# Gate and up products of the first feed-forward by Strassen's seven products, in an encoder step on eight cores

## The chip, the cores and the metric

The program runs on all 8 cores of one Trainium2 chip, each core working on its own copy of the data that it needs. A core has TensorE (PE, its weight loads are PEld), VectorE (DVE), ScalarE (ACT), GpSimd (POOL), the queue of SyncE (SP), and 16 DMA engines. The metric is the device time of the slowest core in microseconds (us). There are 1024 prompt frames and 16 sample frames per core. A core computes the first feed-forward and the keys and values for all 1040 of its columns (the prompt up to its own 128 frames, padded at the front, and its sample stream), and everything behind that for its own 144.

## The reference, cut to what matters

```python
def swiglu_ffn(x, g, w_gate, w_up, w_down):
    h = rmsnorm(x, g)
    return (jax.nn.silu(h @ w_gate) * (h @ w_up)) @ w_down
...
def trunk_layer(x, lp, mem_k, mem_v, a_k_cache, a_v_cache, conv_prev, s0):
    x = x + 0.5 * swiglu_ffn(x, lp['ffn1_norm'], lp['ffn1_w_gate'], lp['ffn1_w_up'], lp['ffn1_w_down'])
    mix, new_k, new_v, new_conv, new_s = token_mixers(rmsnorm(x, lp['mix_norm']), lp, a_k_cache, a_v_cache, conv_prev, s0)
    x = x + mix
    x = x + cross_attention(x, lp['xattn_norm'], lp['xattn_wq'], lp['xattn_wo'], mem_k, mem_v)
    x = x + 0.5 * swiglu_ffn(x, lp['ffn2_norm'], lp['ffn2_w_gate'], lp['ffn2_w_up'], lp['ffn2_w_down'])
    return x, new_k, new_v, new_conv, new_s
```

The model width is 1024, the feed-forward's inner width 2816, all in fp32. The change lies in the first line of `trunk_layer`.

## The kernel before

Activations lie with the features on the 128 partitions: `x1` is 128 x 8 chunks x 1040 columns. The columns are worked in 4 blocks (`NBLK`) of 260 (`BLK`). An fp32 product of the first feed-forward and of the key and value projections is made of three passes (`three_passes`, line 296): each factor is split in an upper part of type fp32r and the rest, and upper x upper, upper weight x lower activation and lower weight x upper activation are summed in one PSUM bank. So a product over 8 chunks is 24 matmuls of 260 columns.

**Weights.** `weights_sync` (SP) loads units of 128 x 1024 in two raw buffers, `weights_split` (POOL) makes `w_hi` (line 334) and `w_lo` (line 337) of each, in three places. A place is free when the products that read it are done (`unit_done`).

**First feed-forward.** It runs in 11 turns (`TURNS`). A turn has 6 units: gate and up of two inner chunks of 128, and their two down units. PE makes for each of the four gate and up units a product per block (16 products of 24 matmuls), then the 32 down products (4 blocks x 8 output chunks) of 6 matmuls each. Products take the PSUM banks in a ring of 6 (`RING`), and `released` waits for the reader of the product six before. ScalarE makes `gate` by Silu from PSUM (line 496). VectorE makes `hid` and `h_hi` as up x gate (lines 505 and 506), `h_lo` = `hid` - `h_hi` (line 509), and adds the down products to `x1` (line 546).

**First norm.** `FirstNorm` and `Norm`: ScalarE squares, VectorE sums the 8 chunks (line 206), PE sums over the partitions with a matrix of ones (line 215), ScalarE takes the root (lines 264 and 267), VectorE scales (line 274), ScalarE makes `xh` (line 281), VectorE `xl` (line 287). It begins with two half blocks.

**Behind it.** The projections for keys and values use the same units and split (POOL), then come band attention, the gated delta rule, mixing, cross attention and the second feed-forward, all in plain fp32 products (line 354) with units of 512 KB that SP loads in eight buffers over the same memory.

All order is written out by hand: each engine has its own instruction list, made in the functions below, and each instruction starts when its semaphores allow it and the one before it on its engine is issued. Nothing overtakes within an engine.

## Time and profile before

| | us |
|---|---|
| median of 3 runs | 1584.54 |
| lowest and highest run | 1584.12, 1765.25 |
| the profiled execution: its span on the slowest core | 1583.2 |
| the spans of the 8 cores in it | 1570.6 to 1583.2 |
| PE busy in it | 1492.8 (94%) |
| DVE, ACT, POOL busy in it | 634.1, 228.6, 407.1 |

The profile is one execution on its slowest core. A busy PE is one that has a matmul in flight. Rows of a timeline begin with the start in us from the span's start and the duration in us; the bracket at the end of a row is the idle time in front of it and what ended it. "x8" is the number of instructions in a row. A group of instructions shows its number, the busy time and the mean duration in ns.

### The profile page before, as it was taken

The numbers are of one execution on the slowest core, as the hardware profiler recorded it, in microseconds if no ns is written. First come the engines' busy times: TensorE is split into PE (matmuls) and PEld (weight loads), VectorE is DVE, ScalarE is ACT, GpSimd is POOL, SyncE is SP. The second block draws the span as 40 slices with busy tenths as digits, with TensorE's granted clock in tenths as the row PEclk, the third lists the DMA queues.
The fourth block names the chain that finished last, engine by engine and source line by source line (L and its number), as shares of the span: only waits on it lengthen the run. The fifth ranks groups of instructions, "written<-read, shape, count | busy, mean of one in ns | idle before, by whom it ended". The sixth has DMA issues, their size and how long they took to land.

```text
span 1583.2 us, 27064 instructions; the slowest of 8 cores (1570.6 to 1583.2 us)
## 1 busy us (share of the span) xinstructions
PE 1492.8 (94%) x11893; PEld 1442.1 (91%) x11893; DVE 634.1 (40%) x1248; ACT 228.6 (14%) x482; POOL 407.1 (26%) x215
## 2 busy tenths in 40 slices
PE   2899999999999999999989999799999998889997
PEld 2899999999999999999979997668899998879997
DVE  6762443424344342433495912732336442221001
ACT  2400000000000000000131211353212111121001
POOL 4143434253333425333333551300202000000000
PEclk9999999999999999999999999899999998899999
DMA  6011111111111111111101114924200003946783
GB/s 189 14 53 55 42 53 41 41 54 41 54 50 45 41 41 54 41 54 54 41 27 41 41 67 178 326 82 121 86 6 18 31 1 115 303 154 225 265 270 134
DMA packets 43140, 140.54 MB, mean 89 GB/s; under 512 B 4640, under 2 KB 11872, under 8 KB 41872
## 3 DMA queue, kind: packets, MB, share of 16 engines
q1 hardware_dynamic: 36848, 122.33, 23.7%
q0 software_dynamic: 2096, 11.39, 2.1%
q10 hardware_dynamic: 4080, 5.08, 0.9%
q8 instruction: 95, 1.56, 0.4%
q14 instruction: 21, 0.17, 0.0%
HBM read 133.12 MB, written 5.67 MB: 88 GB/s over the span
## 4 chain that ended last, share of the span: by engine, by line
PE 86%; DVE 7%; DMA 3%; ACT 1%; issue 1%; POOL 1%; DVEq 0%; ACTq 0%
PE psum L296 53%; PE psum L354 13%; PE psum L1416 3%; PE psum L1964 3%; PE psum L1428 2%; DVE tmp L274 2%; PE psum L684 2%; PE psum L582 2%; DVE partial L206 1%; DMA bias<-bias_in 1%; PE psum L1438 1%; DMA plain<-plain_units 1%; POOL bias L713 1%; DMA x<-xt 1%; PE psum L985 1%
## 5 line engine op out<-in xcount | busy, mean ns | idle before, releaser
L334 POOL TENSOR_TENSOR w_hi<-w_raw,zero 128x1024 fp32r<-128x1024 f32 x82 | 157.3, 1918 | 568.0 <-PE psum L296 555.4
L296 PE MATMUL psum<-xh,w_hi 128*128 128x260 f32 (+1 forms) x1728 | 247.9, 286 | 18.9 <-DVE xl L287 17.5
L296 PE MATMUL psum<-xl,w_hi 128*128 128x260 f32 (+1 forms) x1728 | 245.7, 285 | 0.0
L296 PEld LDWEIGHTS psum<-xh,w_hi 128*128 128x128 f32 x1728 | 226.2, 190 | 21.0 <-DVE xl L287 18.9
L296 PE MATMUL psum<-xh,w_lo 128*128 128x260 f32 (+1 forms) x1728 | 244.0, 283 | 0.0
L296 PEld LDWEIGHTS psum<-xl,w_hi 128*128 128x128 f32 x1728 | 225.4, 190 | 0.0
L296 PEld LDWEIGHTS psum<-xh,w_lo 128*128 128x128 f32 x1728 | 223.3, 188 | 0.0
L337 POOL TENSOR_TENSOR w_lo<-w_raw,w_hi 128x1024 fp32r<-128x1024 f32 x82 | 201.1, 2452 | 6.4
L546 DVE SCALAR_TENSOR_TENSOR x<-psum,x 128x260 f32<-128x260 f32 x352 | 145.8, 426 | 81.8 <-PE psum L296 81.8
L505 DVE TENSOR_TENSOR hid<-psum,gate 128x260 f32<-128x260 f32 x88 | 37.7, 429 | 350.7 <-PE psum L296 350.4
L296 PE MATMUL psum<-h_hi,w_hi 128*128 128x260 f32 x704 | 142.4, 284 | 0.6 <-DVE x L546 0.6
L296 PE MATMUL psum<-h_hi,w_lo 128*128 128x260 f32 x704 | 142.1, 283 | 0.0
L296 PE MATMUL psum<-h_lo,w_hi 128*128 128x260 f32 x704 | 141.6, 282 | 0.0
L496 ACT ACTIVATE gate<-psum 128x260 f32<-128x260 f32 x88 | 33.9, 387 | 669.2 <-PE psum L296 668.1
L296 PEld LDWEIGHTS psum<-h_hi,w_hi 128*128 128x128 f32 x704 | 108.9, 189 | 1.0 <-DVE x L546 0.9
L296 PEld LDWEIGHTS psum<-h_lo,w_hi 128*128 128x128 f32 x704 | 108.9, 189 | 0.0
L296 PEld LDWEIGHTS psum<-h_hi,w_lo 128*128 128x128 f32 x704 | 108.1, 188 | 0.0
L354 PE MATMUL psum<-h_f,plain 128*128 128x144 f32 x704 | 89.9, 286 | 1.3 <-DVE h_f L255 1.3
L354 PEld LDWEIGHTS psum<-h_f,plain 128*128 128x128 f32 x704 | 87.8, 190 | 1.5 <-issue 1.5
L509 DVE TENSOR_TENSOR h_lo<-hid,h_hi 128x260 fp32r<-128x260 f32 x88 | 73.0, 829 | 9.1
L354 PE MATMUL psum<-tmp,plain 128*128 128x144 f32 (+1 forms) x448 | 61.4, 297 | 2.8 <-DMA plain<-plain_units 2.7
L354 PEld LDWEIGHTS psum<-tmp,plain 128*128 128x128 f32 x448 | 59.5, 199 | 3.5 <-issue 3.2
(337 smaller groups left out, 1586.4 us busy)
## 6 DMA issues: line engine op xcount, KB each, us to landing
plain<-plain_units SPq DMA_DIRECT2D x142, 512.0 KB, 4.8
w_raw<-units SPq DMA_DIRECT2D x82, 512.0 KB, 3.3
x<-xt SPq DMA_DIRECT2D x4, 1040.0 KB, 11.7
bias<-bias_in POOLq DMA_DIRECT2D x2, 1280.0 KB, 18.5
ka_out<-ka ACTq DMA_DIRECT2D x1, 1312.0 KB, 4.7
mem<-memt POOLq DMA_DIRECT2D x1, 1024.0 KB, 7.9
kc<-kc_in POOLq DMA_DIRECT2D x1, 1024.0 KB, 14.1
vc<-vc_in POOLq DMA_DIRECT2D x1, 1024.0 KB, 19.7
```

The costliest lines, as they stand in the source:

```text
L274: m = dve.scalar_tensor_tensor(out=self.tmp[n % len(self.tmp)][:, c, 0:w], in0=self.x[:, c, self.at(n)], scalar=self.k.gains[:, g:g + 1], ...
L296: mm = pe.matmul(out, wl if part == 2 else wh, xl if part == 1 else xh, start=(part == 0 and i == 0), stop=(part == 2 and i == last))
L334: pool.tensor_tensor(k.w_hi[s][:, :], k.w_raw[u % RAW][:, :], k.zero[:, 0:1].to_broadcast([P, D]), ALU.add)\
L337: pool.tensor_tensor(k.w_lo[s][:, :], k.w_raw[u % RAW][:, :], k.w_hi[s][:, :].bitcast(F32), ALU.subtract)\
L354: mm = pe.matmul(out, k.plain[q % PLAIN][:, (place + c) * P:(place + c + 1) * P], xs(c), start=(c == 0), stop=(c == n - 1))
L496: act.activation(k.gate[:, blk(n)], k.ps[j % RING][:, 0:BLK], ACT.Silu).then_inc(k.gate_made, 1)
L505: dve.tensor_tensor(hid, up, g, ALU.mult).then_inc(k.hid_made, 1)
L509: dve.tensor_tensor(k.h_lo[:, c, blk(n)], hid, k.h_hi[:, c, blk(n)].bitcast(F32), ALU.subtract).then_inc(k.h_ready, 1)
L546: dve.scalar_tensor_tensor(out=x, in0=k.ps[j % RING][:, 0:BLK], scalar=0.5, in1=x, op0=ALU.mult, op1=ALU.add).then_inc(k.x_added, 1)
L582: mm = pe.matmul(bank[:, toks], k.mem[:, c, toks], k.plain[q % PLAIN][:, c * P:(c + 1) * P], start=(c == 0), stop=(c == KD - 1))
L1416: mm = pe.matmul(out, nt[:, j, :], self.halves(x[:, j * n:(j + 1) * n], l)[:, :, 0, :], start=True, stop=True)
L1964: mm = pe.matmul(tail_bank(k, d, 5), k.plain[q % PLAIN][:, d * P:(d + 1) * P], k.hid2[:, i % 2, :], start=(i == 0 and d % 3 == 0), stop=(i ...
```

## The change

The gate and the up unit of one inner chunk form a weight matrix of 2 x 2 quarters: rows gate and up, columns the first and the second half of the 8 feature chunks. Two neighbouring blocks of columns form the other factor, again 2 x 2. Their product takes seven products of quarters instead of eight, after sums of quarters on both sides (the form of Winograd, with the products kept in the order A11, A12, S2, S1, S3, S4, A22). There are 22 such pairs of units (two in a turn), and each meets two sides z = 0, 1, a side being two blocks. One product is 4 chunks x 3 passes = 12 matmuls of 260 columns, a pair 14 products.

- POOL adds weight quarters (`add_weights`, four operations of 128 x 512 a pair) and makes the lower parts, now per half unit (128 x 512). In the first feed-forward ScalarE makes the upper parts (`upper_half`), four halves ahead of PE (`LEAD`). There are 5 slots for half units (`SLOTS`) and 6 raw buffers.
- VectorE adds the products up: `u2` = P1 + S2's, `c22` in two steps, `c12`, and c21 in `u2`; P1 is first copied out of PSUM by ScalarE (`copy_p1`). Then SiLU on ScalarE, `hidden` = the product of gate and up on VectorE, the upper part of it on ScalarE, the lower part on VectorE.
- The down products run by halves of the output chunks and in the block order 1, 3, 0, 2, except in the last turn, and start at a bank of their own. The first product of a turn waits for all of the additions to `x1` of the turn before.
- In the first norm PE sums the squares of all 8 chunks itself; VectorE makes the quarter sums of the activations once (four a side), and splits 7 terms a side.
- x is loaded in halves of blocks, weights in halves of units. The masks of the delta rule are loaded behind the projections (POOL's queue, ahead of mem), all but one, and two waits for them stand in front of the delta rule.
- In the projections POOL still makes both parts, now by half unit, and a sixth slot is used.

```diff
@@ weights
+def upper_half(k, act, w):
+
+    t, r = divmod(w, HALVES_TURN)
+    half_free(k, act, w)
+    if r >= 2 * KINDS:
+        raw_there(k, act, half_raw(w))
+    else:
+        p, j = 2 * t + r // KINDS, r % KINDS
+        if j in (K_A11, K_A12, K_A22):
+            raw_there(k, act, pair_raw(p, {K_A11: 0, K_A12: 1, K_A22: 3}[j]))
+        else:
+            act.wait_ge(k.w_added, 4 * p + {K_S2: 2, K_S1: 2, K_S4: 3, K_S3: 4}[j])
+    act.activation(k.w_hi[PLACES[w]][:, :], half_fp32(k, w)[:, :], ACT.Copy).then_inc(k.half_hi, 1)
...
+def add_weights(k, pool, p):
+
+    w = pair_half(p, K_S2)
+    r11, r12, r21, r22 = (k.w_raw[pair_raw(p, m) % RAWS][:, :] for m in range(4))
+    s1, s2 = k.w_sum[PLACES[w + 1]][:, :], k.w_sum[PLACES[w]][:, :]
+    for m in range(4):
+        raw_there(k, pool, pair_raw(p, m))
+    for v in (w, w + 1):
+        half_free(k, pool, v)
+    pool.tensor_tensor(s1, r21, r22, ALU.add).then_inc(k.w_added, 1)
+    pool.wait_ge(k.w_added, 4 * p + 1)
+    pool.tensor_tensor(s2, s1, r11, ALU.subtract).then_inc(k.w_added, 1)
+    pool.wait_ge(k.w_added, 4 * p + 2)
+    pool.wait_ge(k.half_split, w)
+    pool.tensor_tensor(r12, r12, s2, ALU.subtract).then_inc(k.w_added, 1)
+    pool.tensor_tensor(r21, r11, r21, ALU.subtract).then_inc(k.w_added, 1)
+    pool.wait_ge(k.w_added, 4 * p + 4)
+
+
+def lower_half(k, pool, w):
+
+    pool.wait_ge(k.half_hi, w + 1)
+    pool.tensor_tensor(k.w_lo[PLACES[w]][:, :], half_fp32(k, w)[:, :], k.w_hi[PLACES[w]][:, :].bitcast(F32), ALU.subtract)\
+        .then_inc(k.half_split, 1)
@@ FirstFfn.tensor
+        def product(p, j, z):
+            w = pair_half(p, j)
+            pe.wait_ge(k.half_split, w + 1)
...
+            if j == K_A11:
+                if p and p % 2 == 0:
+                    pe.wait_ge(k.x_added, DOWN * (p // 2 - 1) + DOWN)
+                elif p:
+                    pe.wait_ge(k.gated, gated_no(p - 1, "c11", z))
+            elif j == K_A12:
+                pe.wait_ge(k.gated, gated_no(p, "p1", z))
...
+            s, out = PLACES[w], k.ps[2 * (0, 0, 1, 2, 3, 2, 3)[j] + z][:, 0:BLK]
+            first, last = j not in (K_A12, K_S4, K_A22), KH - 1
+            for part in range(3):
+                for c in range(KH):
...
+            for i, (n, d) in enumerate(down_order(t)):
+                h, cols = d // KH, slice(d % KH * P, d % KH * P + P)
+                pe.wait_ge(k.half_split, down_half(t, 1, h) + 1)
+                pe.wait_ge(k.h_ready, 2 * NBLK * t + NBLK + READY[n])
@@ FirstFfn.scalar
+        for t in range(TURNS):
+            for q in range(2):
+                p = 2 * t + q
+                for j in range(KINDS):
+                    for z in range(SIDES):
+                        if p and j == K_A11:
+                            self.copy_p1(act, p, z)
+                        if p and j == K_A12:
+                            self.gate11(act, p, z)
+                        if j == K_S4:
+                            self.gate12(act, p, z)
+                    if j == K_A22:
+                        for n in READY:
+                            self.upper(act, p, n)
+                    w = pair_half(p, j) + LEAD
+                    if 8 <= w < H_KV and (p or j >= 4):
+                        upper_half(k, act, w)
+            for w in range(down_half(t, 0, 0) + LEAD, down_half(t, 1, 1) + LEAD + 1):
+                if w < H_KV:
+                    upper_half(k, act, w)
@@ FirstFfn.vector
+                if p:
+                    for step in (self.add_u2, self.start_c22, self.add_c22):
+                        for z in range(SIDES):
+                            step(dve, p, z)
+                for z in range(SIDES):
+                    self.add_c12(dve, p, z)
+                for z in range(SIDES):
+                    self.hidden(dve, p, 2 * z + 1)
+                self.add_c21(dve, p, 0)
+                self.hidden(dve, p, 0)
+                self.lower(dve, p, 1)
+                self.lower(dve, p, 3)
+                self.add_c21(dve, p, 1)
+                self.hidden(dve, p, 2)
+                self.lower(dve, p, 0)
+                self.lower(dve, p, 2)
```

How the change moves instructions. First ScalarE, from the last products of the first pair of a turn (the third turn here) to the second pair: `c_170` is the gate of the second block (Silu in place), `w_sum` a sum of weight quarters, `c_171` and `g_169` the hidden blocks, `u_168` the copy of P1.

```order
L763 ACTIVATE c_170<-c_170 128x260 [waits combined] x2
L490 ACTIVATE w_hi_91<-w_sum_103 128x512 [waits w_added,dense_done]
L768 ACTIVATE h_hi<-c_171 128x260 [waits hid_made] x2
L768 ACTIVATE h_hi<-g_169 128x260 [waits hid_made] x2
L490 ACTIVATE w_hi_92<-w_sum_104 128x512 [waits w_added,dense_done]
L751 ACTIVATE u_168<-psum 128x260 [waits hid_made,dense_done] x2
L490 ACTIVATE w_hi_93<-w_raw_85 128x512 [waits w_added,dense_done]
L758 ACTIVATE g_169<-psum 128x260 [waits h_ready,dense_done] x2
```

Before, ScalarE had in all of the turns nothing but `gate` there (one row of 87); now weight halves stand between the hidden blocks and the copies of P1.

Second POOL at the same place: lower parts, then the four sums of the second pair, then lower parts again.

```order
L515 TENSOR_TENSOR w_lo_98<-w_raw_90,w_hi_92 128x512 [waits half_hi]
L502 TENSOR_TENSOR w_sum_106<-w_raw_85,w_raw_86 128x512 [waits weights1_landed,dense_done,weights0_landed,weights5_landed,weights4_landed]
L504 TENSOR_TENSOR w_sum_105<-w_sum_106,w_raw_89 128x512 [waits w_added]
L507 TENSOR_TENSOR w_raw_90<-w_raw_90,w_sum_105 128x512 [waits half_split,w_added]
L508 TENSOR_TENSOR w_raw_85<-w_raw_89,w_raw_85 128x512
L515 TENSOR_TENSOR w_lo_99<-w_sum_105,w_hi_93 128x512 [waits half_hi,w_added]
L515 TENSOR_TENSOR w_lo_100<-w_sum_106,w_hi_94 128x512 [waits half_hi]
```

Before, POOL had two operations of 1024 columns for each unit, `w_hi` and `w_lo`, each behind a semaphore wait; the fourth sum now follows the third without one.

Third VectorE behind a pair: `c_171` is c22, `c_170` c12, `g_169` the gate of the first block.

```order
L865 TENSOR_TENSOR c_170<-psum,u_168 128x260 [waits hid_made,combined,dense_done] x2
L883 TENSOR_TENSOR c_171<-c_171,c_170 128x260 [waits combined,gated] x2
L871 TENSOR_TENSOR u_168<-psum,u_168 128x260 [waits combined,dense_done]
L883 TENSOR_TENSOR g_169<-g_169,u_168 128x260 [waits combined,gated]
L888 TENSOR_TENSOR h_lo<-c_171,h_hi 128x260 [waits gated] x2
L871 TENSOR_TENSOR u_168<-psum,u_168 128x260 [waits combined,dense_done]
L883 TENSOR_TENSOR g_169<-g_169,u_168 128x260 [waits combined,gated]
L888 TENSOR_TENSOR h_lo<-g_169,h_hi 128x260 [waits gated] x2
```

Before, each product of an up unit was followed by three operations, of which one (`h_lo`) had both inputs in SBUF; now eight of a pair's 18 have.

## Rows read from the trace of the kernel before

**Rows 1.** The page: the span, and the chain that ended last by engine and line

```profile
span 1583.2 us, 27064 instructions; the slowest of 8 cores (1570.6 to 1583.2 us)
...
PE 86%; DVE 7%; DMA 3%; ACT 1%; issue 1%; POOL 1%; DVEq 0%; ACTq 0%
PE psum L296 53%; PE psum L354 13%; PE psum L1416 3%; PE psum L1964 3%; PE psum L1428 2%; DVE tmp L274 2%; PE psum L684 2%; PE psum L582 2%; DVE partial L206 1%; DMA bias<-bias_in 1%; PE psum L1438 1%; DMA plain<-plain_units 1%; POOL bias L713 1%; DMA x<-xt 1%; PE psum L985 1%
```

**Rows 2.** Busy time by stretch: PE, PEld, DVE, ACT, POOL, then granted clock, DMA

```profile
500.00:600.00 100.00, 100.00 (x837) 100.00 (x836) 42.44 (x94) 3.48 (x9) 35.29 (x17) 1.00 0.12 38
```

**Rows 3.** Groups by shape, VectorE: busy us, mean ns, idle before

```profile
L546 DVE SCALAR_TENSOR_TENSOR x<-psum,x 128x260 f32<-128x260 f32 x352 | 145.8, 426 | 81.8 <-PE psum L296 81.8
L509 DVE TENSOR_TENSOR h_lo<-hid,h_hi 128x260 fp32r<-128x260 f32 x88 | 73.0, 829 | 9.1
...
L505 DVE TENSOR_TENSOR hid<-psum,gate 128x260 f32<-128x260 f32 x88 | 37.7, 429 | 350.7 <-PE psum L296 350.4 <-ACT gate L496 0.3
...
L287 DVE TENSOR_TENSOR xl<-tmp,xh 128x1040 fp32r<-128x1040 f32 x2 | 2.5, 1235 | 0.0
```

**Rows 4.** The same, POOL

```profile
L713 POOL TENSOR_TENSOR bias<-bias,mask 128x640 f32<-128x640 f32 x8 | 12.0, 1532 | 0.0
...
L1492 POOL TENSOR_TENSOR mt<-nt,masks 128x512 f32<-128x512 f32 x8 | 10.1, 1268 | 120.3 <-DVE nt L1610 120.3
```

**Rows 5.** The same, ScalarE

```profile
L496 ACT ACTIVATE gate<-psum 128x260 f32<-128x260 f32 x88 | 33.9, 387 | 669.2 <-PE psum L296 668.1 <-DVE h_hi L506 1.1
...
L1506 ACT ACTIVATE dt<-dt 128x512 f32<-128x512 f32 x8 | 5.1, 633 | 20.8 <-DVE dt L1588 20.8
...
L267 ACT ACTIVATE rinv<-rinv 128x260 f32<-128x260 f32 x7 | 2.9, 421 | 0.2
```

**Rows 6.** Timeline, all engines, where a gate product ends in the last turn

```profile
766.94 1.12 PE L296 MATMUL psum<-xh,w_hi 128*128 128x260 f32 x8
767.14 0.39 ACT L496 ACTIVATE gate<-psum 128x260 f32<-128x260 f32 x1 [2.49 <-PE psum L296]
767.25 1.89 POOL L334 TENSOR_TENSOR w_hi<-w_raw,zero 128x1024 fp32r<-128x1024 f32 x1 [7.04 <-PE psum L296]
```

**Rows 7.** Lines 509 and 1110: durations in ns, least, median and greatest

```profile
L509 DVE TENSOR_TENSOR h_lo<-hid,h_hi x88: 429/717/1589, 57.8 to 779.5; 128x260 fp32r<-128x260 f32 x88
...
L1110 DVE COPY qz<-qa x2: 193/6260/12328, 1006.1 to 1018.5; 64x64 f32<-64x64 f32 x2
```

**Rows 8.** Timeline of POOL and of VectorE around 434 us

```profile
433.73 1.89 POOL L334 TENSOR_TENSOR w_hi<-w_raw,zero 128x1024 fp32r<-128x1024 f32 x1 [7.12 <-PE psum L296]
435.70 2.47 POOL L337 TENSOR_TENSOR w_lo<-w_raw,w_hi 128x1024 fp32r<-128x1024 f32 x1
...
434.49 1.42 DVE L509 TENSOR_TENSOR h_lo<-hid,h_hi 128x260 fp32r<-128x260 f32 x1
```

**Rows 9.** Timeline, all engines, in the first norm

```profile
16.00 13.47 DVE L274 SCALAR_TENSOR_TENSOR tmp<-x,gains,rinv 128x130 f32<-128x130 f32 x16
...
38.19 3.29 DVE L274 SCALAR_TENSOR_TENSOR tmp<-x,gains,rinv 128x260 f32<-128x260 f32 x8 [1.76 <-ACT rinv L267]
```

**Rows 10.** Timeline of PE around the start of the projections

```profile
804.85 0.70 PE L215 MATMUL psum<-partial,ones 128*128 128x260 f32 x2 [1.59 <-DVE partial L206]
...
806.13 1.11 PE L296 MATMUL psum<-xh,w_hi 128*128 128x260 f32 x8
...
817.51 1.13 PE L296 MATMUL psum<-xh,w_lo 128*128 128x260 f32 x8
821.13 0.71 PE L215 MATMUL psum<-partial,ones 128*128 128x260 f32 x2 [2.50 <-DVE partial L206]
823.37 2.10 PE L296 MATMUL psum<-xh,w_hi 128*128 128x260 f32 x8 [1.53 <-DVE xl L287]
825.26 1.83 PE L296 MATMUL psum<-xl,w_hi 128*128 128x260 f32 x8
826.93 1.12 PE L296 MATMUL psum<-xh,w_lo 128*128 128x260 f32 x8
```

More of the change, by code:

```diff
@@ L186, in wait @@
     def wait(self, eng, signal, n):
-        eng.wait_ge(signal, self.before + n)
+        first = NBLK if any(signal is s for s in self.k.first_too) else 0
+        eng.wait_ge(signal, first + self.before + n)
     def at(self, n):
@@ L2205, in _ @@
             def _(pe):
-                for stage in (first, ffn1, projections, attention, delta, mix, cross, ffn2):
+                for stage in (ffn1, projections, attention, delta, mix, cross, ffn2):
                     stage.tensor(pe)
```

720 lines of the change are left out of this document (492 added, 228 removed).

## The prediction

> **What bounds the kernel now.** I read the chain of work that ended last first: PE holds 86% of it, and line 296, the products of three passes, 53% [rows 1]. Then the busy time by stretch: between 500 and 600 us PE is busy all of the time, runs 837 matmuls of 260 columns, and its clock is granted in full; POOL has 35 us of work, VectorE 42, ScalarE under 4 [rows 2]. So the first feed-forward is PE-bound without a gap, at 100 / 837 = 0.1194 us a matmul, and whoever removes matmuls there gains only what the smaller engines do not turn into waits. The product of 12 matmuls that the change makes lasts 1.43 us, the down product of 6 lasts 0.72 us, a pair of the new kind (14 products) 20.05 us, the 32 down products of a turn 22.9 us.
>
> Second, the engines' own prices: VectorE takes 0.43 us for 260 columns, ScalarE 0.39 out of PSUM, 0.42 out of SBUF and 0.63 for 512 columns; a POOL operation on 512 columns takes 1.27 us [rows 3 to 5]. A reader starts 0.20 us after the next product's first matmul, POOL 0.31 us after it [rows 6]: the gate product ends at 766.94, ScalarE starts at 767.14 and POOL at 767.25.
>
> Third, how VectorE and POOL meet. VectorE's h_lo reads two tensors in SBUF. Alone it takes 0.43 us, at most 1.59 [rows 7]. The one that starts at 434.49 lasts until 435.91, 0.29 us after POOL's operation of 433.73 has ended at 435.62; POOL's next one, behind a semaphore wait, starts at 435.70 [rows 8]. So it stood still until POOL was done and slipped into the gap. Where POOL's operations follow without a wait (the eight on bias, 1.53 us each), a copy of 64 columns took 12.33 us, all eight of them [rows 4, 7]. The operations with an operand in PSUM keep their 0.43 us throughout [rows 3].
>
> **The change part by part.** (A) Each pair of units takes 168 matmuls instead of 192: 22 x 24 = 528 fewer, 528 x 0.1194 = -63.0 us. This is all that it removes from the path.
>
> (B) From the first pair of a turn to the second. Count from the end of the first pair's S4 products, t = 0. PE goes on with A22 (two products, to 2.87) and the next A11 (to 5.73), then wants the next A12, which waits for ScalarE's copy of P1. That copy stands in ScalarE's queue behind the uppers of the hidden blocks and two upper weight halves, S2 before them and S1 after. POOL can start the pair's four sums only when the slot of S4 is free: S1 from 0.31 to 1.56, S2 to 2.9 or 3.0, the two in place to 5.6, back to back, then the lower part of S2 to 7.0. In the same time VectorE has, in this order: c12 (PSUM, until 0.7), hidden of 1 (two SBUF inputs: held to POOL's first end, 1.85), hidden of 3 (held, 3.3), c21 (3.65), hidden of 0 (held through the two sums without a gap, 5.9), lower of 1 (held, 7.3), lower of 3 (7.7), c21 of the other side (8.05), hidden of 2 (8.6). ScalarE then has the upper of 2 (9.0), the upper half S1 (9.7) and the copy (10.1). PE starts A12 at 10.15 where it could have at 5.73: 4.4 us lost. The bounds: nothing, if the copy were there in time; 1.5 us, if POOL held nobody, since ScalarE's upper half S2 still waits for two sums (2.9 us) and the five further ScalarE operations and the VectorE ones between them end at 7.2. I take 4.4, the value by [rows 8], since these VectorE operations are of just that form. Eleven times: +48.4.
>
> (C) From the down products to the next turn. Before, the first gate product waited only for its bank. Now A11 waits for the last x_added: 0.20 + 0.43 + 0.05 = 0.7 us. POOL's sums again start at the end of the down products, ScalarE has the upper halves S2 and S1 (ready at 2.95, until 4.2) ahead of the copy of P1, which ends at 4.6; A12 could start at 0.7 + 2.87 = 3.55. That is 1.1 more, and 1.8 in all, ten times: +18.0. S2's lower part is there at 6.9, PE wants it at 7.5.
>
> (D) From the second pair to the down products. The first down product needs lower of 1: A22's first product ends 1.43 after S4, c21 until 2.06, hidden of 0 held by one POOL operation to 3.3, lower of 1 to 3.8. PE is free at 2.87: 1.0 us lost in ten turns. The last turn begins with block 0, whose lower part is the third: until 5.5, 2.6 us. Sum +12.6. Without the hold it would be 0.3 and 1.0, so 4.
>
> (E) The start. PE lost 806.13 - 6336 x 0.1194 = 49.6 us before the projections began, of it about 2 in the norm's waits at the end, which stay [rows 9, 10]. Now the sums of squares go to PE and two reductions leave, so that VectorE begins to scale at about 14 instead of 16.0. But it then has 32 scales of 0.41 (13.1 us), eight term subtractions and 14 lower parts of 1040 columns, 22 x 1.24 = 27.2 us [rows 3], and the adds out of PSUM, 2.6. That is 57 us; POOL's ten operations of 1.27 beside it hold it for up to 12.7 more. So the first pair ends near 70, and 70 - 20.05 = 50 stands against 47.6: +3, between -8 and +8.
>
> (F) Behind the feed-forward. A projection unit is split in four operations instead of two (0.5 us at the one unit that PE waits for), and 320 KB of masks go ahead of mem and bias at a time when the DMA is full: +2.
>
> (G) The clock. Between 818.64 and 823.37 PE had 0.7 us of work; after that the granted clock was at the lower level, 1.2 GHz, for a while: 16 matmuls took 826.93 - 823.37 = 3.56 us instead of 1.91, 1.65 lost. The idle of 1.59 us at 804.85 cost nothing [rows 10]. Each stall of (B) leaves PE idle some 4.2 us, near the first row. I take 1.4 for each, since part of a low stretch may fall into the idle itself: 11 x 1.4 = +15.4, between 0 and 18.2.
>
> Without cost: ScalarE's 198 upper halves (18 x 0.63 = 11.3 us in a turn of 63) and the raw loads of half the size, which wait for no one as POOL reads them late; if that cover went, a load of 3.3 us would fall in front of POOL's sums.
>
> Sum: -63.0 + 48.4 + 18.0 + 12.6 + 3 + 2 + 15.4 = +36.4. The profiled execution has 1583.2 us, so 1619.6; the median of the runs is 1584.5, 1.3 above it, so 1621.
>
> A rule of the Trainium skill speaks against even this: TensorE: Matmul & The Clock Gate, section A second HAM failure mode, tells of a kernel where PE was idle for moments between groups of matmuls often enough that the clock swung between its levels. By it the 21 shorter stalls of (C) and (D) would cost clock too, by the row at 804.85 they do not.
>
> **The rivals.** First, the stalls stay but the clock does not fall (for it: the 1.59 us at 804.85; against it: 818 to 823). Without (G) the time is 1605, slower by 1.4%, which is not slower as measured here. It decides from a loss of 1.1 us in each of the 11 places: below that, the time stays under 1616.
>
> Second, POOL holds VectorE less than [rows 8] say: (B) 16.5, (D) 4, (E) -8, (G) 0. Then -63 + 16.5 + 18 + 4 - 8 + 2 = -30.5, 1554. Against it: the form of the operations and the 12.33 us of [rows 7].
>
> Third, the change keeps what it removes: every wait is hidden, and -63 + 3 + 2 gives 1526. For it: engines with more than half of their time free [rows 2]. Against it: the orders in ScalarE's and VectorE's queues, which no free time mends.
>
> Fourth, the shorter stalls lower the clock as well: 21 x 1.65 = 35 more, 1655. This is the rule just named; the row at 804.85 speaks against it.
>
> **How the numbers follow.** Forecast 0.50, first rival 0.25, second 0.10, third 0.07, fourth 0.04, and 0.04 for a worse start or a longer queue than I found. The forecast's own range is 1600 to 1635 (stalls of 3.6 to 4.7 us, start, clock). The range of all is 1578 to 1640: it leaves out the third rival, the fourth and most of the second. A measurement of this kernel tells about 2% from no change, so the line is at 1616: the forecast puts 0.36 of its 0.50 above it, the first rival 0.08, the fourth and the rest 0.08: slower 0.52, faster 0.10 (third rival and the lower part of the second), within 0.38.
>
> **What would show it.** In the profile after, 0.1194 us a matmul within products and 168 matmuls a pair show (A). (B) shows as PE idle before the second pair's A12, released by ScalarE's copy, and as mean times of the SBUF-only VectorE operations well above 0.43 us; 11 idles below 2 us would be the second rival. (C) and (D) show as 0.7 and about 1 us of PE idle behind x_added and h_ready. (G) shows as a granted clock under 1.00 in the stretches of the feed-forward, where it is 1.00 now. The prediction fails if VectorE's hidden products are not held, or if the sums of POOL start before S4 is done.

## The result, and the profile after

| | before | changed |
|---|---|---|
| median of the runs, us | 1584.12 | 1635.09 |
| span of the profiled execution | 1583.2 | 1633.3 |
| the first projection's product starts at | 806.13 | 854.30 |
| busy time of PE | 1492.8 | 1473.5 |

The changed kernel is slower: the ratio is 1.0317, with a 95% interval of 1.0301 to 1.0333. Of the 50.1 us between the two profiled spans, 48.2 lie ahead of the projections and 1.9 behind them. In some executions the cores of a die run at a lower granted clock and take longer (one of the changed kernel's five took 1814.76 us); medians take in all executions, ratios leave these out.

The page of the changed kernel: the busy time of each engine, and the chain of work that ended last.

```profile
span 1633.3 us, 27724 instructions; the slowest of 8 cores (1614.6 to 1633.3 us)
PE 1473.5 (90%) x11419; PEld 1411.9 (86%) x11419; DVE 712.3 (44%) x1384; ACT 390.8 (24%) x820; POOL 510.7 (31%) x402
...
PE 76%; DVE 11%; issue 4%; DMA 3%; POOL 3%; ACT 2%; SPq 0%; ACTq 0%; DVEq 0%; POOLq 0%
```

PE holds 76% of the chain instead of 86% [rows 1]; VectorE, the issue time, POOL and ScalarE took what it lost. No engine is busier than PE, so PE's lost time is waiting and the slow matmuls behind a wait, and the timeline of PE over one turn (203 to 275 us) shows where. The bracket is the idle time ahead of a row and what ended it.

```profile
203.07 0.71 PE L708 MATMUL psum<-bh,w_hi 128*128 128x260 f32 x4 [0.61 <-DVE x L957]
...
206.95 0.72 PE L708 MATMUL psum<-bh,w_hi 128*128 128x260 f32 x4 [0.77 <-ACT u L751]
...
231.28 0.75 PE L708 MATMUL psum<-bh,w_hi 128*128 128x260 f32 x4 [4.00 <-ACT u L751]
...
250.96 0.48 PE L404 MATMUL psum<-h_hi,w_hi 128*128 128x260 f32 x2 [0.69 <-POOL w_lo L515]
```

These are the four places of (C), (C), (B) and (D), in this order. From a row's regular start to its real one PE lost 0.16 us more than its bracket: 0.8, 0.9, 4.2 and 0.85. The next turn has the same first row at 274.88, so a turn takes 71.81 us, where its 528 matmuls need 63.04 at the 0.1194 us of [rows 2]. Of the 8.77 us between them the four waits are 6.75, the slow matmuls behind the longest one 1.6 (below), and 0.4 have no row of their own.

The same place between the pairs, all engines but PE, with t = 0 at 221.38 (the end of the S4 products). This is the chain that (B) told step by step.

```profile
221.72 1.29 POOL L502 TENSOR_TENSOR w_sum<-w_raw,w_raw 128x512 f32<-128x512 f32 x1 [3.87 <-PE psum L708]
221.93 2.80 DVE L883 TENSOR_TENSOR c<-c,c 128x260 f32<-128x260 f32 x2
...
223.09 1.35 POOL L504 TENSOR_TENSOR w_sum<-w_sum,w_raw 128x512 f32<-128x512 f32 x1
...
224.52 1.36 POOL L507 TENSOR_TENSOR w_raw<-w_raw,w_sum 128x512 f32<-128x512 f32 x1
...
225.17 1.00 DVE L883 TENSOR_TENSOR g<-g,u 128x260 f32<-128x260 f32 x1
...
225.85 1.47 POOL L508 TENSOR_TENSOR w_raw<-w_raw,w_raw 128x512 f32<-128x512 f32 x1
...
226.09 2.92 DVE L888 TENSOR_TENSOR h_lo<-c,h_hi 128x260 fp32r<-128x260 f32 x2
...
227.40 1.33 POOL L515 TENSOR_TENSOR w_lo<-w_sum,w_hi 128x512 fp32r<-128x512 f32 x1
...
229.92 0.42 ACT L768 ACTIVATE h_hi<-g 128x260 fp32r<-128x260 f32 x1 [3.29 <-DVE g L883]
230.24 0.61 ACT L490 ACTIVATE w_hi<-w_sum 128x512 fp32r<-128x512 f32 x1
230.76 0.65 ACT L751 ACTIVATE u<-psum 128x260 f32<-128x260 f32 x2
```

Read it by the ends. VectorE's two hidden products (line 883) need 0.43 us each and took 2.80 together, to 224.73; the next took 1.00, to 226.17; the two lower parts (line 888) took 2.92, to 229.01. Each of these ends lies 0.3 us behind the end of one POOL operation (224.44, 225.88, 228.73). ScalarE idles 3.29 us for the last hidden product, then does the upper of 2, an upper weight half and the copies, the first of which releases PE at 231.28.

The groups of VectorE by shape (busy us, mean ns of one) say how general that is. With both operands in SBUF and POOL at work beside them 932 ns; with one operand in PSUM 429 as in [rows 3]; and the last lower parts of a pair, which have both operands in SBUF too but stand where POOL waits for ScalarE, 426.

```profile
L883 DVE TENSOR_TENSOR c<-c,c 128x260 f32<-128x260 f32 x44 | 40.1, 932 | 1.6 <-ACT c L763 0.8
...
L857 DVE TENSOR_TENSOR c<-psum,c 128x260 f32<-128x260 f32 x44 | 18.9, 429 | 42.2 <-PE psum L708 42.0
L888 DVE TENSOR_TENSOR h_lo<-g,h_hi 128x260 fp32r<-128x260 f32 x44 | 18.7, 426 | 3.2 <-ACT h_hi L768 0.6
```

The clock behind the stall, from the timeline of PE: a row holds four matmuls, the distance of two starts is 0.48 us in full clock and was about 0.87 here.

```profile
231.84 1.05 PE L708 MATMUL psum<-bl,w_hi 128*128 128x260 f32 x4
232.69 1.07 PE L708 MATMUL psum<-bh,w_lo 128*128 128x260 f32 x4
...
235.28 0.65 PE L708 MATMUL psum<-bh,w_lo 128*128 128x260 f32 x4
```

And by stretch (after the busy times, the granted clock): 0.50 means 1.2 GHz, the lower of its two levels. From 237 to 239 us it is 1.00 again.

```profile
233.00:235.00 2.00, 2.00 (x11) 2.00 (x11) 0.00 (x0) 0.39 (x1) 0.45 (x1) 0.50 0.00 0
```

The sixteen matmuls from 231.84 to 235.28 took 3.44 us instead of 1.91: 1.5 lost in each turn, with the slower first row 1.6.

The start, from the timelines of PE and then of VectorE. It is the part that went otherwise than forecast.

```profile
8.51 6.16 PE L582 MATMUL psum<-sq,ones 128*128 128x260 f32 x16 [8.51 <-ACT sq L593]
18.68 6.21 PE L582 MATMUL psum<-sq,ones 128*128 128x260 f32 x16 [4.02 <-ACT sq L593]
27.38 3.77 PE L582 MATMUL psum<-sq,ones 128*128 128x260 f32 x16 [1.06 <-ACT sq L593]
...
75.07 1.20 PE L708 MATMUL psum<-bh,w_hi 128*128 128x260 f32 x4 [4.30 <-DVE c L851]
...
87.73 0.72 PE L708 MATMUL psum<-bh,w_hi 128*128 128x260 f32 x4 [3.82 <-ACT u L751]
...
25.88 3.72 DVE L619 SCALAR_TENSOR_TENSOR b<-x,gains,rinv 128x260 f32<-128x260 f32 x4 [2.91 <-ACT rinv L605]
...
70.38 4.21 DVE L665 TENSOR_TENSOR bl<-x_sum,bh 128x1040 fp32r<-128x1040 f32 x2
```

Each row of 16 matmul records is one sum of squares of 260 columns over eight chunks in fp32, and it holds PE and everything behind it for 3.8 to 6.2 us. VectorE waits 2.91 us for the root of the second sum. The wait that ends at 75.07 is for the addition of c22 (line 851), which stands on VectorE behind the two lower parts of 70.38. The first pair ends 3.82 + 0.16 + 2.86 us (the idle, and the next A11) ahead of the last row: 80.9.

### The profile page after: what moved, and what is told of

Read it like the earlier page. It is cut to its first block, busy times and chain, and to the rows that moved or that the text cites. A ratio compares the mean times of both kernels' runs of the same rounds, so it can differ in the third digit from the quotient of the medians.

```text
span 1633.3 us, 27724 instructions; the slowest of 8 cores (1614.6 to 1633.3 us)
## 1 busy us (share of the span) xinstructions
PE 1473.5 (90%) x11419; PEld 1411.9 (86%) x11419; DVE 712.3 (44%) x1384; ACT 390.8 (24%) x820; POOL 510.7 (31%) x402
## 4 chain that ended last, share of the span: by engine, by line
PE 76%; DVE 11%; issue 4%; DMA 3%; POOL 3%; ACT 2%; SPq 0%; ACTq 0%; DVEq 0%; POOLq 0%
PE psum L708 22%; PE psum L404 22%; PE psum L563 13%; PE psum L1827 3%; PE psum L2377 3%; PE psum L1839 2%; PE psum L1094 2%; PE psum L993 2%; DMA bias<-bias_in 2%; DVE h_lo L888 1%; DVE c L883 1%; PE psum L1849 1%; DVE tmp L382 1%; DVE g L883 1%; DMA x<-xt 1%
## 5 line engine op out<-in xcount | busy, mean ns | idle before, releaser
L515 POOL TENSOR_TENSOR w_lo<-w_raw,w_hi 128x512 fp32r<-128x512 f32 x186 | 248.1, 1347 | 280.0 <-ACT w_hi L490 277.0
L708 PE MATMUL psum<-bh,w_hi 128*128 128x260 f32 x1232 | 210.0, 294 | 79.0 <-ACT u L751 61.2
L708 PEld LDWEIGHTS psum<-bh,w_hi 128*128 128x128 f32 x1232 | 176.9, 197 | 86.1 <-issue 84.4
L708 PE MATMUL psum<-bl,w_hi 128*128 128x260 f32 x1232 | 204.5, 289 | 0.0
L708 PE MATMUL psum<-bh,w_lo 128*128 128x260 f32 x1232 | 203.6, 288 | 0.0
L708 PEld LDWEIGHTS psum<-bl,w_hi 128*128 128x128 f32 x1232 | 176.2, 197 | 0.0
L708 PEld LDWEIGHTS psum<-bh,w_lo 128*128 128x128 f32 x1232 | 174.6, 195 | 0.0
L490 ACT ACTIVATE w_hi<-w_raw 128x512 fp32r<-128x512 f32 x154 | 93.1, 626 | 178.5 <-PE psum L404 92.0
L515 POOL TENSOR_TENSOR w_lo<-w_sum,w_hi 128x512 fp32r<-128x512 f32 x44 | 58.2, 1335 | 30.9 <-ACT w_hi L490 29.3
L533 POOL TENSOR_TENSOR w_hi<-w_raw,zero 128x512 fp32r<-128x512 f32 x32 | 39.9, 1248 | 69.5 <-PE psum L404 65.2
```

The lines of the kernel that those rows point to most:

```text
L490: act.activation(k.w_hi[PLACES[w]][:, :], half_fp32(k, w)[:, :], ACT.Copy).then_inc(k.half_hi, 1)
L515: pool.tensor_tensor(k.w_lo[PLACES[w]][:, :], half_fp32(k, w)[:, :], k.w_hi[PLACES[w]][:, :].bitcast(F32), ALU.subtract)\
L533: pool.tensor_tensor(k.w_hi[PLACES[w]][:, :], k.w_raw[half_raw(w) % RAWS][:, :], k.zero[:, 0:1].to_broadcast([P, HALF]), ALU.add)\
L708: mm = pe.matmul(out, (k.w_lo if part == 2 else k.w_hi)[s][:, cols], (k.bl if part == 1 else k.bh)[z][j][:, c, :], start=(first and part = ...
```

## The experiments

The theory under test has three parts. The stall between pairs is a chain over three engines: POOL's sums, then VectorE's operations with two SBUF inputs, then ScalarE's queue, in which the copy of P1 stands last. The clock is a cost of its own on top of the idle. And PE has 63 us less work, so that with the waits gone the kernel is faster than before. Against each stands a rival: that the copy is late by itself, that the stall costs its idle only, or that the waits just move on to the next place.

### The copies ahead of the upper halves

```diff
+                    if p % 2 and j == K_A11:
+                        for v in (K_S2, K_S1):
+                            upper_half(k, act, pair_half(p, v))
+                    for z in range(SIDES):
...
-                    if 8 <= w < H_KV and (p or j >= 4):
+                    if 8 <= w < H_KV and (p or j >= 4) and not (q == 0 and j in (K_S4, K_A22)):
```

> The changed kernel, with one thing moved on ScalarE: from the first pair of a turn to the second, the copies of P1 stand ahead of the upper weight halves S2 and S1 instead of behind them. My theory (ScalarE's order and POOL's hold on VectorE share the stall): ScalarE's two operations go out of the chain, and POOL's lower part of S2 comes later, so that it no longer holds VectorE's lower of 1. By the chain of the prediction the copy is there at about 8.1 us after the S4 products instead of 10.1, so PE's idle in front of the second pair's A12 falls from 4.0 to about 2.0 us in all eleven turns: 22 us less, and if the clock then stays up, another 1.6 to 2.0 us a turn, 18 to 22 less: 1592 to 1613 us. Rival (ScalarE's order is the whole cause and POOL holds nobody): the idle goes to zero and the time to about 1570. Second rival (only VectorE matters): the idle stays at 4.0.

Measured: 1603.92 us (1601.45 to 1604.16), ratio to before 1.0123 (1.0104 to 1.0141), 31 us less than the changed kernel. PE's timeline at the same place:

```profile
221.59 1.21 PE L708 MATMUL psum<-bh,w_hi 128*128 128x260 f32 x4 [2.41 <-ACT u L751]
222.59 1.07 PE L708 MATMUL psum<-bl,w_hi 128*128 128x260 f32 x4
...
361.69 0.72 PE L708 MATMUL psum<-bh,w_hi 128*128 128x260 f32 x4 [2.40 <-ACT u L751]
362.25 0.64 PE L708 MATMUL psum<-bl,w_hi 128*128 128x260 f32 x4
```

The idle fell from 4.00 to 2.41 us, and a small change of order in one queue gives back three fifths of what the change lost. But PE still waits for the same copy, which now stands only behind the hidden block that VectorE makes last. The clock falls behind this idle in four of the ten turns that have it (in the row of 222.59 four matmuls take 1.07 us), and in the other six it does not (0.64 in the row of 362.25). So the gain is in part the shorter idle and in part the clock, and 2 us of it are a first pair that ended earlier in this execution, at 78.8.

### Thirty matmuls that only fill

```diff
+                if p % 2 and z == 0:
+                    pe.wait_ge(k.combined, combined_no(p - 1, "u2", z))
+                    for i in range(30):
+                        pe.matmul(k.ps[2][:, 0:BLK], k.w_hi[PLACES[w]][:, 0:P], k.bh[0][1][:, 0, :], start=True, stop=True,
+                                  skip_group_check=True)
```

> The changed kernel, with 30 extra matmuls of 260 columns (3.6 us) on PE in front of each second pair's first A12 product, written to a PSUM bank whose contents are not needed; they fill the time in which PE waits there and change no result. Theory (the stalls of 4.0 us let the clock fall to its lower level and that costs some 1.6 to 2.0 us in each of the eleven turns): the granted clock is 1.00 through the feed-forward and the time falls by 17 to 22 us although PE has 330 matmuls more, to about 1615. Rival (the clock costs nothing): the time stays at 1635.

Measured: 1614.61 us (1612.02 to 1619.41), ratio 1.0188 (1.0166 to 1.0211), 20.5 us less than the changed kernel though PE does more. In the timeline the first product behind the fill comes 0.30 us after it, and the next four matmuls take the normal 0.64.

```profile
229.15 0.75 PE L713 MATMUL psum<-bh,w_hi 128*128 128x260 f32 x4 [0.30 <-ACT u L756]
229.74 0.64 PE L713 MATMUL psum<-bl,w_hi 128*128 128x260 f32 x4
```

The fill begins at 225.05 and the product at 229.15, 4.1 us later, as without it (4.2), so the copy is no earlier and the gain is clock. A turn takes 70.21 us (201.00 to 271.21) instead of 71.81, which is 1.6 for each stall, as I read it from the rows. The projections begin at 839.63, 14.7 us earlier; the 20.5 us between the medians are more than this execution shows, and what the rest is stays open.

### One more POOL addition behind the sums

```diff
+    if p % 2:
+        pool.tensor_tensor(k.w_hi[PLACES[w + 1]][:, :], r22, r22, ALU.add).then_inc(k.extra, 1)
```

> The changed kernel, with one more POOL operation of 128x512 that adds two tensors in SBUF, right behind the fourth weight sum of each second pair of a turn, into a slot that is not in use; no result depends on it. Theory (a POOL operation that reads SBUF holds VectorE's operations with two SBUF inputs): hidden of 0 and all behind it come 1.3 us later, PE's idle before the second pair's A12 grows from 4.0 to about 5.3 us, and the time by 11 x 1.3 = 14 us or a little more, to about 1650. Rival (POOL holds nobody, ScalarE's wait for the second sum makes the stall): nothing waits for the extra operation, the time stays at 1635.

Measured: 1686.18 us, which can't be compared, as cores of one die had a granted clock of only 0.90. In the profile the cores of the other die have 1626.6 to 1636.1 us, median 1632.7, where the medians of the changed kernel's two dies are 1628.5 and 1629.7. PE's idle on one of these cores (core 2), and POOL and VectorE ahead of it:

```profile
227.12 1.22 POOL L512 TENSOR_TENSOR w_hi<-w_raw 128x512 fp32r<-128x512 f32 x1
228.31 1.44 POOL L519 TENSOR_TENSOR w_lo<-w_sum,w_hi 128x512 fp32r<-128x512 f32 x1
...
229.07 0.96 DVE L887 TENSOR_TENSOR g<-g,u 128x260 f32<-128x260 f32 x1
...
231.43 1.21 PE L712 MATMUL psum<-bh,w_hi 128*128 128x260 f32 x4 [4.30 <-ACT u L755]
```

The idle grew by 0.3 us, not by 1.3: my expectation missed. The added operation took the place of the lower part of S2, which had held the lower part of 3 in any case; that lower part of S2 now runs later and holds the last hidden product instead, which took 0.96 us and not 0.43. So what an operation more on POOL costs depends on whether VectorE was held at that place anyway; here half a microsecond of VectorE's time was left of 1.3, and 0.3 of it reached PE. Against the rival this growth alone says little; the memsets below say more.

### Three POOL memsets in the same place

```diff
+    if p % 2:
+        for i in range(3):
+            pool.memset(k.w_hi[PLACES[w + 1]][:, :].bitcast(F32), 0.0).then_inc(k.extra, 1)
+            pool.wait_ge(k.extra, 3 * (p // 2) + i + 1)
```

> As the run with one more POOL addition, but instead of the addition three POOL memsets of 128x512 in the same place, which write SBUF and read nothing; no result depends on them. Theory (what holds VectorE is POOL's reading): VectorE's operations run beside the memsets, and as these push POOL's lower part of S2 back behind lower of 1 and lower of 3, the stall gets shorter than in the changed kernel, 3 us or a little more instead of 4.0: 1622 to 1632 us. Rival (any POOL operation that touches SBUF holds VectorE): the stall grows by the duration of the memsets, the time is above 1640.

Measured: 1617.7 us (1616.62 to 1627.18), ratio 1.0226 (1.019 to 1.0263): 17 us less than the changed kernel, with more work for POOL, and 4 us below the range that I expected. PE's idle is 2.93 us, as expected; behind it the clock fell in seven of ten turns only, which I had not counted. VectorE and POOL in its timeline:

```profile
221.24 1.85 DVE L894 TENSOR_TENSOR h_lo<-c,h_hi 128x260 fp32r<-128x260 f32 x2
...
222.40 1.68 POOL L513 MEMSET w_hi<- 128x512 f32 x3
...
223.53 0.43 DVE L889 TENSOR_TENSOR g<-g,u 128x260 f32<-128x260 f32 x1
```

Two lower parts took 1.85 us instead of 2.92, and the hidden product of 223.53 ran at its bare 0.43 us in the middle of the memsets. POOL being busy holds nobody; what holds VectorE is POOL's operations with inputs in SBUF (all of those here have two). The Trainium skill, SBUF — State Buffer, section Who interferes with whom, says that VectorE and GpSimd contend only for a port pair that they share, as an exclusive lock, and that a VectorE instruction with two SBUF inputs contends with a GpSimd instruction that reads SBUF but not with one that only writes it. The traces agree: 0.43 us with one operand in PSUM or beside memsets, 0.93 on average with both in SBUF beside POOL's additions.

### Order at the start

```diff
         self.add_u2(dve, 0, 1)
-        norm.lower(dve, 0, T4)
-        norm.lower(dve, 1, T4)
         self.start_c22(dve, 0, 1)
         self.add_c22(dve, 0, 1)
+        norm.lower(dve, 0, T4)
+        norm.lower(dve, 1, T4)
```

> In the first pair alone VectorE adds up c22 of side 1 (2 instructions) ahead of the two lower parts of the first norm's last chunk, which GpSimd holds up. Theory (the start's idle of 4.30 us at 75.07 is TensorE waiting for a bank whose reader stands behind those two lower parts): that idle goes and nothing takes its place, -3.5 to -5 us, about 1630.5 us. Rival (the lower parts themselves are what the next product waits for, so the wait only changes its name): 1634 to 1636 us. The rest of the program stays as it is either way.

Measured: 1634.38 us (1631.73 to 1724.63), which is no difference. The idle of 4.30 us is gone, but the next one, ahead of the second pair, is longer, 4.78 for 3.82 us, and the slow clock behind it stays:

```profile
86.71 1.19 PE L708 MATMUL psum<-bh,w_hi 128*128 128x260 f32 x4 [4.78 <-ACT u L751]
```

This kernel's sums of squares ran 1.45 us later in its profile (28.83 for 27.38), so 86.71 stands against 89.18: 2.5 us gained there, and 3.1 at the projections (852.61 for 854.30, and the 1.45). The first pair itself ends 3.4 us earlier (78.9, less the 1.45, for 80.9), and the longer idle behind it takes 1 of them back. That is less than its runs scatter by, so the total of 1634.38 does not decide between theory and rival; by the trace the theory was right on the idle and wrong in that nothing takes its place.

### Sums of squares in one pass

```diff
-            mm = pe.matmul(bank, k.ones[:, :], k.sq[n % 2][:, c, :], start=(c == 0), stop=(c == KD - 1))
+            mm = pe.matmul(bank, k.ones_r[:, :], k.sq[n % 2][:, c, :], start=(c == 0), stop=(c == KD - 1))
...
-    k.sq = [nc.alloc_sbuf_tensor_at(f"sq{i}", [P, KD, BLK], F32, offset=term[1][i]) for i in (T4, T3)]
+    k.sq = [nc.alloc_sbuf_tensor_at(f"sq{i}", [P, KD, BLK], F32R, offset=term[1][i]) for i in (T4, T3)]
```

> The first norm's squares and the ones that they are multiplied with are written in the rounded type that TensorE takes in one pass, not as plain fp32 (the sums lose some precision by it); nothing else differs. Theory (the start came 10 us later than forecast mainly because each sum's matmuls took 3.8 to 6.2 us instead of about 1, and the roots behind them came late): the sums take 1 to 1.5 us each, the first pair ends 5 to 10 us earlier, 1625 to 1630 us. Rival (the sums' end hangs on x's landings and the squares, and their duration is mostly waiting): the first pair ends less than 2 us earlier, 1633 to 1636 us.

Measured: 1636.28 us (1629.3 to 1645.99), ratio 1.0322 (1.0252 to 1.0391). The total lies above the expected range and leaves it open. Its trace does not: the first sum starts where it did, a sum is eight records instead of sixteen, and the idle that had ended at 75.07 ends 5 us earlier. The first pair ends at 76.5, 4.4 earlier, a little less than the 5 to 10 expected. The projections begin at 847.25, 7.05 earlier, but 1.6 of that is a fall of the clock that stayed away behind the idle of 3.21 us ahead of the second pair.

```profile
8.54 1.20 PE L582 MATMUL psum<-sq,ones_r 128*128 128x260 f32 x4 [8.54 <-ACT sq L593]
16.57 2.20 PE L582 MATMUL psum<-sq,ones_r 128*128 128x260 f32 x8 [4.62 <-ACT sq L593]
...
70.06 1.21 PE L708 MATMUL psum<-bh,w_hi 128*128 128x260 f32 x4 [4.30 <-DVE c L851]
...
82.73 0.72 PE L708 MATMUL psum<-bh,w_hi 128*128 128x260 f32 x4 [3.21 <-ACT u L751]
```

Behind them this core lost 10 us in a stretch far from the change, which has the granted clock 0.85 (1041 to 1241 us), where the changed kernel's has 0.96. So what the sums cost is shown for the start, and what it is worth in the total is not.

### Three orders together

```diff
-                if p and p % 2 == 0:
-                    pe.wait_ge(k.x_added, DOWN * (p // 2 - 1) + DOWN)
-                elif p:
+                if p:
                     pe.wait_ge(k.gated, gated_no(p - 1, "c11", z))
...
             elif j == K_S2 and p:
+                if p % 2 == 0:
+                    pe.wait_ge(k.x_added, DOWN * (p // 2 - 1) + DOWN)
...
-                self.add_c21(dve, p, 0)
-                self.hidden(dve, p, 0)
-                self.lower(dve, p, 1)
-                self.lower(dve, p, 3)
-                self.add_c21(dve, p, 1)
-                self.hidden(dve, p, 2)
+                if p % 2:
+                    self.lower(dve, p, 1)
+                    self.lower(dve, p, 3)
+                for z in range(SIDES):
+                    self.add_c21(dve, p, z)
+                    self.hidden(dve, p, 2 * z)
+                if p % 2 == 0:
+                    self.lower(dve, p, 1)
+                    self.lower(dve, p, 3)
```

The copies-first order of the first experiment is in it too.

> Three changes of order and nothing else. In odd pairs ScalarE copies the first products' two sides ahead of the upper halves of S2 and S1; in odd pairs VectorE takes the lower parts of 1 and 3 ahead of c21 and the hidden parts, in even pairs c21 and the hidden parts of both sides first; TensorE waits for the additions into x ahead of the second product of a turn instead of the first. Theory (the stall between a turn's pairs is a queue of ScalarE behind a queue of VectorE that stands behind GpSimd's sums): the order of VectorE saves a further 1.2 us of the 2.41 that the copies-first kernel still idled, so about 1.2 us idle are left before the second pair's first product; the clock stays up after them, 1.6 us a turn; the wait of 0.9 us ahead of down's products is gone, that of 0.8 us behind them stays. Against the changed kernel 11 x (4.16 - 1.2 + 1.6) = 50 us and 10 x 0.9 = 9 us less: about 1576 us (1570 to 1588). Rival (the new order only moves the wait: hidden parts or split parts come late for a later product): some other wait of 1 to 2.5 us stands in each turn and the clock falls as before, 1590 to 1605 us.

Measured: 1585.09 us (1582.64 to 1588.53), ratio to before 0.9968 (0.9933 to 1.0003). All of the change's loss is gone, by order alone. PE's timeline, the place at a turn's start and the one between its pairs:

```profile
197.26 0.72 PE L708 MATMUL psum<-bh,w_hi 128*128 128x260 f32 x4 [1.63 <-ACT u L751]
...
218.77 0.71 PE L708 MATMUL psum<-bh,w_hi 128*128 128x260 f32 x4 [1.19 <-ACT u L751]
```

The idle between the pairs is 1.19, as expected; the one ahead of down's products went from 0.69 to 0.35 instead of to nothing, and the two of (C) became one of 1.63. No row behind them is slow: the granted clock is 1.00 from 100 to 750 us. A turn takes 67.1 us. The time is within the expected range but 9 us above its middle: as the rival has it, a wait moved (1.63 at the turn's start, where I had 0.8), but the clock does not fall behind it.

### Five sums instead of four

On top of these orders, in every pair but the first, POOL makes r21 + r22 in S2's place and S1 last, so that it need not wait for S1's place to be free; and the start has the changed order.

```diff
-    for v in (w, w + 1):
-        half_free(k, pool, v)
-    pool.tensor_tensor(s1, r21, r22, ALU.add).then_inc(k.w_added, 1)
...
-    pool.tensor_tensor(s2, s1, r11, ALU.subtract).then_inc(k.w_added, 1)
+    half_free(k, pool, w)
+    pool.tensor_tensor(s2, r21, r22, ALU.add).then_inc(k.w_added, 1)
...
+    pool.tensor_tensor(s2, s2, r11, ALU.subtract).then_inc(k.w_added, 1)
...
+    half_free(k, pool, w + 1)
+    pool.tensor_tensor(s1, s2, r11, ALU.add).then_inc(k.w_added, 1)
```

> The orders of the kernel with three changed orders, in every pair but the first, the changed order of the start, and GpSimd's four sums as five: r21 + r22 is made in S2's place, r11 is taken off there, and S1 = S2 + r11 is made last, when its place is free, so that the sums start one product earlier and are through before VectorE's work of the end of a pair. Theory (all of the stalls come from GpSimd's sums standing in front of VectorE's work and from the orders of two queues): of 7.0 us of idle a turn 0.3 to 1 are left and the clock stays up, 11 x (6.3 + 1.6) = 87 us less at most, and 4 at the start: 1545 us (1538 to 1558), below the kernel before. Rival 1 (the fifth sum and the earlier start take from VectorE elsewhere what they give here): stalls of 1 to 2 us a turn, 1560 to 1575. Rival 2 (a lower limit of TensorE's clock at higher load takes part of the gain): the idle goes but the mean granted clock falls under 0.96, 1570 or more.

Measured: 1559.47 us (1558.49 to 1560.4), ratio to before 0.9833 (0.9814 to 0.9852). It is 1.7% below the kernel before, with an interval clear of 1, and 76 us below the changed one, with 28 us more POOL work. Of a turn's idle two pieces are left:

```profile
210.75 0.73 PE L710 MATMUL psum<-bh,w_hi 128*128 128x260 f32 x4 [0.51 <-ACT u L753]
228.55 0.48 PE L404 MATMUL psum<-h_hi,w_hi 128*128 128x260 f32 x2 [0.34 <-POOL w_lo L517]
```

A turn takes 64.56 us, 7.25 less than the changed kernel's; ten and a half of them are 76, the start gives some 3, and the projections begin at 775.05 instead of 854.30. It is 14 us above what I expected and just above the range; by the idle that is left the theory held, and the first rival's stalls of 1 to 2 us a turn are not there. I had counted 7.9 us for each of eleven turns, and the stretch behind the feed-forward was 3 us longer in this profile (782.1 for 779.0).

### All orders, four sums

> The kernel with all orders changed, but with GpSimd's four sums as in the changed kernel: S1 = r21 + r22 first, which needs the places of both S2 and S1 to be free, so that the sums start only behind the products of S4. It tells how much of the gain the order of the queues gives by itself. Theory (each turn then has the 1.2 us idle that the kernel with three changed orders has before its second pair, and at its start the copies-first order takes away most of the 1.7 us): turn of 65.8 us instead of 64.56, 10.5 x 1.2 = 13 us above the kernel with five sums: 1572 us (1566 to 1578). Rival (five sums brought nothing, the copies-first order in all pairs is what took the idle away): 1559 to 1562 us.

The kernel before had 1583.03 to 1722.42 us beside it, median 1608.39, and this kernel's 1594.13 us (1573.93 to 1705.88) with a ratio of 0.9961 (0.9914 to 1.0009) says little. Its trace says more. A turn takes 66.61 us (212.44 to 279.05), and the idle between the pairs is 1.19 again, with a new one of 1.10 at the third product of a turn, where S2's lower half is late:

```profile
212.44 0.72 PE L708 MATMUL psum<-bh,w_hi 128*128 128x260 f32 x4 [1.19 <-ACT u L751]
...
260.36 0.75 PE L708 MATMUL psum<-bh,w_hi 128*128 128x260 f32 x4 [1.10 <-POOL w_lo L515]
```

The projections begin at 793.29, 18 us later than with five sums, where I had 13 expected. The two kernels differ in the sums alone, so by the traces the fifth addition is worth 18 us: the earlier sums serve both VectorE's work and the weight halves behind them.

### The one-pass sums on top

> The kernel with all orders changed and five sums, and the first norm's sums of squares in one pass as in the kernel with fast sums (less precision in the sums, nothing left out). Theory (the start's sums cost 5 to 7 us that no later wait hides: with fast sums alone the projections began 7 us earlier, at 847.25 instead of 854.30): the projections begin 4 to 6 us earlier than 775.05, and the time is 1554.5 us (1551 to 1557). Rival (the earlier start meets the weights' and x's landings, so that the later pair waits instead): under 2 us of gain, 1557.5 to 1560.

Measured: 1554.83 us, 1550.02 the lowest, ratio 0.9726 (0.9628 to 0.9824, wide because the kernel before had 1583.03 to 1722.42 us beside it). The second pair of a turn stands at 206.41 instead of 210.75, 4.3 us earlier, but the projections begin only 1.7 earlier, at 773.37. The rest went in the last turn, to a fall of the clock that the last section shows. So the time is what I expected in part by luck: the projections moved by less than the 2 us that I had given to the rival, and of the 4.3 us between the two profiled spans 2.6 lie behind them, where the kernels are the same. That this kernel is faster than the one with five sums is not shown.

## Why the prediction was right

The forecast was 1621, from 1578 to 1640; it came to 1635.09. That is just at the upper end of the forecast's own range, 1600 to 1635. The mechanism of the turns was the forecast's own, and one term, the start, was mis-sized.

(A) held. A turn's 71.81 us are 63.04 of matmuls and 8.77 of losses, and the forecast had 4.4 + 1.8 + 1.0 + 1.4 = 8.6. With every order changed and five sums a turn is 64.56, where 576 matmuls, the number before, would need 68.8 at the same rate; so the removed products are gone from the time.

(B) held in its sum: 4.2 for 4.4 us. One step of its chain did not. I let hidden of 0 be "held through the two sums without a gap" until 5.9; it ended at 226.17, at t = 4.8. POOL's third and fourth sum follow each other without a wait, at 224.52 and 225.85, and VectorE's operation slipped through between them. That 1.1 us was lost again in the next steps: the two lower parts then were held by two POOL operations instead of one, and were through at t = 7.6, where I had 7.7. PE's product started at t = 9.9 instead of 10.15.

(C) and (D) held: 1.7 for 1.8 us, and 0.85 for 1.0. In the last turn down's products waited 2.24 us, for 2.6 forecast.

(E) failed, by 10.9 us: the first pair ended at 80.9, not "near 70". I let VectorE begin at about 14, added its work and POOL's hold one behind the other, and let the pair end with them. VectorE did begin at 15.7, 1.7 us later. It then idled 6.9 us ahead of the addition of c22 (1.55, 2.91, 0.19, 1.14 and 1.14), which I had put at nothing: 2.91 were for the second root, which came at 24.92 because the sums of squares stand in PE's queue and last 3.8 to 6.2 us each, and the others for ScalarE's upper parts. And behind its last wait, at 75.07, PE still had 5.8 us of products. These are 14.4 us; work and hold were some 3.5 us less than I had counted. The experiments name two causes: with one-pass sums the first pair ends 4.4 us earlier, and with c22's additions ahead of the two lower parts that POOL held 3.4 us earlier. Together that is 7.8 of the 10.9, if they add up; the other 3 were not tested.

(F) held in its sum: 1.9 for 2. Its two parts were not measured apart.

(G) held in kind and was small in size: 1.6 us by the rows and by the turn with filling matmuls, for 1.4. In the changed kernel the clock fell in all eleven turns. The shorter stalls cost no clock: behind the idles of 0.61 and 0.77 us the matmuls run at 0.64 per four. The Trainium skill, TensorE: Matmul & The Clock Gate, section A second HAM failure mode, tells of short idles between groups of matmuls that make the clock swing, and the fourth rival took it that the shorter stalls would each cost as much as the long ones. In this trace they did not, so the fourth rival fell, and the first rival (no fall of the clock at all) fell with the filling matmuls. The second fell with the rows of 932 ns, and the third with the 8.77 us of a turn.

The sum with the measured terms: 1619.6 + 10 x 0.17 for the turns + 10.9 for the start = 1632.2, and the profiled span is 1633.3.

Not tried: sums in places of their own, so that POOL could begin when it likes.

## What to carry to other kernels

A saving on the engine that is the bound counts only if the chain over the other queues still ends in time: write that chain down operation by operation, with the queue order, before the change, and look at the order of a queue before its load. Here the product removed 63 us and lost 113, to the orders of queues, to the slow clock behind the longest waits and to the start; changed orders in three queues gave 50 of them back, and one extra addition on an engine that is free two thirds of the time, that let the sums start a product earlier, most of what came on top. And a preparation moved to the bounding engine has to be costed with that engine's own rate for its type, since all that follows stands behind it.

## What the runs showed of the hardware that I had not expected

A held VectorE operation gets through after each POOL operation: two took 2.80 or 2.92 us, each pair ending about 0.3 us behind an end of POOL's. It does so also where the next POOL operation follows without a wait, as the hidden product of 225.17 shows, which took 1.00 us and ended between the third and the fourth sum's ends. The copies of [rows 7] that stood for 12.33 us behind eight such operations are of another form (64 columns), and what makes them different is still open.

POOL's memset of 128x512 lasts 0.56 us against 1.2 to 1.5 for an addition, and did not hold VectorE's operations with both inputs in SBUF.

Whether the clock falls is not decided by the length of the idle alone. It did in none of ten turns behind 1.63 us (three orders), in four of ten behind 2.41 (copies first), in seven of ten behind 2.93 (memsets) and in all behind 4.00 (the changed kernel). And at one and the same place of two kernels it did and did not. PE's timeline with the five sums, then with the one-pass sums on top; a row holds two matmuls:

```profile
747.30 0.47 PE L404 MATMUL psum<-h_hi,w_hi 128*128 128x260 f32 x2 [2.76 <-issue]
747.61 0.40 PE L404 MATMUL psum<-h_lo,w_hi 128*128 128x260 f32 x2
```

```profile
742.89 0.77 PE L404 MATMUL psum<-h_hi,w_hi 128*128 128x260 f32 x2 [2.77 <-issue]
743.46 0.64 PE L404 MATMUL psum<-h_lo,w_hi 128*128 128x260 f32 x2
```

Behind an idle of 2.76 us two matmuls take 0.40, behind 2.77 they take 0.64. The granted clock from there to the projections was 1.00 in the first and 0.90 in the second, and this is where the last kernel lost 2.7 of the 4.3 us that it had gained at the start.
